# The last down-projection over 384 tokens, then over 128, with the final norm and the output of the 384 beside the 128

### Which function is being tuned?

```python
def rms_norm(x, w):
    xf = x.astype(jnp.float32)
    y = xf * lax.rsqrt(jnp.mean(xf * xf, axis=-1, keepdims=True) + EPS)
    return (y * w.astype(jnp.float32)).astype(x.dtype)

def conv_ffn(h, w_up, conv_w, conv_b, w_down):      # D_FF_2 = 2816, D_MODEL = 1024
    S = h.shape[1]
    u = jnp.einsum('bsd,df->bsf', h, w_up)
    up = jnp.pad(u, ((0, 0), (CONV_WIDTH_2 - 1, 0), (0, 0)))
    u = conv_b + sum(conv_w[j] * up[:, j:j + S] for j in range(CONV_WIDTH_2))
    gate, val = u[..., :D_FF_2], u[..., D_FF_2:]
    return jnp.einsum('bsf,fd->bsd', jax.nn.silu(gate) * val, w_down)

def second_block(x, ...):
    ...
        x = x + conv_ffn(rms_norm(x, ffn_norm_w[l]), w_up[l], conv_w[l], conv_b[l], w_down[l])
    return rms_norm(x, final_norm_w)
```

### Which lines change?

The last stage no longer runs as the others. Each of its four weight groups keeps its own on-chip `w_hi` and `w_lo` (`end_hi`, `end_lo`; two of each are new and lie where `xg_lo`, `up_a` and other finished buffers were). TensorE first makes all eight tiles over tokens 0 to 383, then all eight again over tokens 384 to 511, with the same weights. Within a tile of the first group the order is by pass, then by chunk. The final norm is two norms, `final_a` for the 384 tokens and `final_b` for the 128; the sum of `final_a` on TensorE stands behind the first group over 128 tokens. The scaling and storing of the 384 are spread between the adds of the 128; the 128 are stored in two transfers of four chunks.

```diff
--- before.py
+++ after.py
@@ -84,16 +84,18 @@
 NORMS = {}
 _q = 0
 for _e, (_name, _n) in enumerate([("pre_mix", 8), ("conv_ln", 4), ("post_mix", 8), ("pre_ffn", 8), ("post_ffn", 8),
-                                  ("attn2", 8), ("ffn2", 8), ("final", 8)]):
+                                  ("attn2", 8), ("ffn2", 8), ("final_a", 8), ("final_b", 8)]):
     NORMS[_name] = (_e, _q, _n)
     _q += _n
 
 ADDED_NORMS = ["conv_ln", "ffn2"]
-LAST_BY_PE = {"post_mix": 2, "post_ffn": 2, "final": 2}
+LAST_BY_PE = {"post_mix": 2, "post_ffn": 2, "final_a": 2, "final_b": 2}
 SUM_READ = {"post_mix": ("stat_done", 1), "post_ffn": ("sum_done", "post_mix"), "ffn2": ("sum_done", "post_ffn"),
-            "final": ("stat_done", 2)}
+            "final_b": ("sum_done", "final_a"), "final_a": ("stat_done", 2)}
 
 MADE = {"pre_mix": 0, "conv": 8, "pre_ffn": 12, "attn2": 20, "ffn2": 28}
+
+ENDS = [slice(0, 3 * P), slice(3 * P, S)]
 
 MAGIC = 1.5 * 2.0 ** 23
 TWO_PI = [6.28125, float(np.float32(0.0019350051879882812)), 2 * np.pi - 6.28125 - float(np.float32(0.0019350051879882812))]
@@ -224,6 +226,8 @@
     act_p = [at(f"act_p{s}", 56 + 2 * s, [P, S]) for s in range(2)]
 
     xg_hi, xg_lo = at("xg_hi", 32, [P, DC, S], F32R), at("xg_lo", 48, [P, DC, S], F32R)
+    end_hi = w_hi + [at(f"w_hi_end{s}", kb, [P, 6, 256], F32R) for s, kb in ((2, 48), (3, 64))]
+    end_lo = w_lo + [at(f"w_lo_end{s}", kb, [P, 6, 256], F32R) for s, kb in ((2, 54), (3, 94.5))]
     up_a = [at(f"up_a{s}", 64 + 2 * s, [P, S]) for s in range(2)]
     up_b = [at(f"up_b{s}", 68 + 2 * s, [P, S]) for s in range(2)]
     up_p = [at(f"up_p{s}", 86.5 + 2 * s, [P, S]) for s in range(2)]
@@ -447,8 +451,12 @@
                 stage_loads(st[name])
             for k in range(DC):
                 sp.wait_ge(sem["fin_done"], k + 1)
-                sp.dma_start(out[:, k], y[:, k]).then_inc(sem["out_done"], 16)
-            sp.wait_ge(sem["out_done"], 16 * DC)
+                sp.dma_start(out[:, k, ENDS[0]], y[:, k, ENDS[0]]).then_inc(sem["out_done"], 16)
+            for part in range(2):
+                four = slice(4 * part, 4 * part + 4)
+                sp.wait_ge(sem["fin_done"], DC + 4 * part + 4)
+                sp.dma_start(out[:, four, ENDS[1]], y[:, four, ENDS[1]]).then_inc(sem["out_done"], 16)
+            sp.wait_ge(sem["out_done"], 16 * (DC + 2))
 
 
         @block.tensor
@@ -466,16 +474,16 @@
                 o_ps_read(name)
                 mm(o_ps, ones[:, :], sq_sum[:, :], start=True, stop=True).then_inc(sem["stat_done"], 1)
 
-            def stat_sum_and_last(name):
+            def stat_sum_and_last(name, cols=slice(0, S), into=o_ps):
 
                 e, q0, n = NORMS[name]
                 q1 = q0 + n - LAST_BY_PE[name]
                 pe.wait_ge(sem["sum_done"], q1)
                 o_ps_read(name)
-                mm(o_ps, ones[:, :], sq_sum[:, :], start=True, stop=False)
+                mm(into[:, cols], ones[:, :], sq_sum[:, cols], start=True, stop=False)
                 for q in range(q1, q0 + n):
                     pe.wait_ge(sem["sq_done"], q + 1)
-                    mm(o_ps, ones[:, :], sq[q % 2][:, :], start=False, stop=(q == q0 + n - 1)).then_inc(sem["sum_done"], 1)
+                    mm(into[:, cols], ones[:, :], sq[q % 2][:, cols], start=False, stop=(q == q0 + n - 1)).then_inc(sem["sum_done"], 1)
 
             def stat_chunks(name, into=o_ps, chunks=None):
 
@@ -858,8 +866,32 @@
                     gemm(st["up0"], xg_hi, xg_lo, ready=("made_lo", MADE["ffn2"], 0), beside=lambda: stat_sum("ffn2"))
                 else:
                     gemm(st[f"up{r}"], xg_hi, xg_lo)
-                gemm(st[f"down{r}"], mid_hi, mid_lo, ready=("mid_lo_done", 8 + FC + PART_AT[r], 0))
-            stat_sum_and_last("final")
+                if r < 2:
+                    gemm(st[f"down{r}"], mid_hi, mid_lo, ready=("mid_lo_done", 8 + FC + PART_AT[r], 0))
+
+            dn = st["down2"]
+
+            def end_tile(into, slot, t, side):
+
+                for n, (w, xv) in enumerate(((end_hi, mid_hi), (end_lo, mid_hi), (end_hi, mid_lo))):
+                    for k in range(dn.kc):
+                        if side == 0 and slot == 0 and t == 0 and n == 0:
+                            pe.wait_ge(sem["mid_lo_done"], 8 + FC + PART_AT[2] + k + 1)
+                        last = mm(into, w[slot][:, k, t * P:(t + 1) * P], xv[:, k, ENDS[side]],
+                                  start=(n == 0 and k == 0), stop=(n == 2 and k == dn.kc - 1))
+                return last
+
+            for k in range(4):
+                weights(dn.g0 + k)
+                for t in range(2):
+                    end_tile(bank[2 * (k % 2) + t][:, ENDS[0]], k, t, 0).then_inc(sem["tile_done"], 1)
+            for k in range(4):
+                for t in range(2):
+                    last = end_tile(bank[4 + k][:, P * t:P * t + P], k, t, 1)
+                last.then_inc(sem["tile_done"], 1)
+                if k == 0:
+                    stat_sum_and_last("final_a", ENDS[0], bank[0])
+            stat_sum_and_last("final_b", ENDS[1], bank[2])
 
 
         @block.scalar
@@ -912,31 +944,31 @@
                     act.wait_ge(sem["group_free"], stage.g0 + k)
                 ins_of().then_inc(sem["group_free"], 1)
 
-            def squares(name, of, wait, chunks=None):
+            def squares(name, of, wait, chunks=None, cols=slice(0, S)):
                 e, q0, n = NORMS[name]
                 for c in chunks or range(n):
                     if q0 + c >= 2:
                         act.wait_ge(sem["sum_done"], q0 + c - 1)
                     wait(c)
-                    A(sq[(q0 + c) % 2][:, :], of(c), ACT.Square).then_inc(sem["sq_done"], 1)
-
-            def rstd(width, wait, load=True, dst=rs, src=o_ps):
+                    A(sq[(q0 + c) % 2][:, cols], of(c), ACT.Square).then_inc(sem["sq_done"], 1)
+
+            def rstd(width, wait, load=True, dst=rs, src=o_ps, cols=slice(0, S)):
 
                 if load:
                     nc.scalar.preload_act_table_set("natural_log_exp_and_others")
                 wait()
-                A(ln_ms[:, :], src, ACT.Ln, scale=1.0 / width, bias=scol("eps")).then_inc(sem["ms_done"], 1)
+                A(ln_ms[:, cols], src[:, cols], ACT.Ln, scale=1.0 / width, bias=scol("eps")).then_inc(sem["ms_done"], 1)
                 norms[0] += 1
                 act.wait_ge(sem["ms_done"], norms[0])
-                A(dst[:, :], ln_ms[:, :], ACT.Exp, scale=-0.5).then_inc(sem["rs_done"], 1)
-
-            def norm_rstd(name, width, load=True, dst=rs, src=o_ps):
+                A(dst[:, cols], ln_ms[:, cols], ACT.Exp, scale=-0.5).then_inc(sem["rs_done"], 1)
+
+            def norm_rstd(name, width, load=True, dst=rs, src=o_ps, cols=slice(0, S)):
                 def wait():
                     if name in ADDED_NORMS:
                         act.wait_ge(sem["stat_done"], ADDED_NORMS.index(name) + 1)
                     else:
                         act.wait_ge(sem["sum_done"], NORMS[name][1] + NORMS[name][2])
-                rstd(width, wait, load, dst, src)
+                rstd(width, wait, load, dst, src, cols)
 
             def made(m, dst, shift=None, func=None):
 
@@ -1412,9 +1444,23 @@
                 if r:
                     split_hi(st[f"up{r}"], 1, 1, 0)
                 run(st[f"up{r}"], conv_gated(st[f"up{r}"], r), early=True)
-                run(st[f"down{r}"], squares_after(st["down2"], "final", lambda c: x[:, c, :]) if r == 2
-                    else (lambda i, s, k, ahead: ahead()))
-            norm_rstd("final", D)
+                if r < 2:
+                    run(st[f"down{r}"], lambda i, s, k, ahead: ahead())
+
+            dn = st["down2"]
+            nc.scalar.preload_act_table_set("natural_log_exp_and_others")
+            for k in range(4):
+                if k < 3:
+                    act.wait_ge(raw_full[(k + 1) % 2], 16 * (dn.g0 // 2 + (k + 1) // 2 + 1))
+                    act.wait_ge(sem["tile_done"], 2 * dn.g0)
+                    A(end_hi[k + 1][:, 0:dn.kc, :], raw[(k + 1) % 2][:, 0:dn.kc, :], ACT.Copy).then_inc(sem["w_hi_done"], 1)
+                act.wait_ge(sem["group_free"], dn.g0 + k + 1)
+                squares("final_a", lambda c: x[:, c, ENDS[0]], lambda c: None, [2 * k, 2 * k + 1], ENDS[0])
+            norm_rstd("final_a", D, load=False, src=bank[0], cols=ENDS[0])
+            for k in range(4):
+                act.wait_ge(sem["group_free"], dn.g0 + 4 + k + 1)
+                squares("final_b", lambda c: x[:, c, ENDS[1]], lambda c: None, [2 * k, 2 * k + 1], ENDS[1])
+            norm_rstd("final_b", D, load=False, src=bank[2], cols=ENDS[1])
 
 
         @block.vector
@@ -2074,19 +2120,54 @@
                 if r:
                     split_lo(st[f"up{r}"], 1, 1)
                 run(st[f"up{r}"], conv_gated(st[f"up{r}"], r), early=True)
-                run(st[f"down{r}"], add_to(x, st[f"down{r}"]))
-
-            freed(st["down2"], 3)
+                if r < 2:
```

(52 more changed lines are left out.)

### What did one profiled run look like?

One profiled execution on the slowest core, in us unless ns is written; L12 is line 12 of the kernel. 1 busy time (PEld: TensorE's weight loads), 2 busy tenths in 40 slices (PEclk: granted clock), 3 DMA queues, 4 the chain that ended last, 5 costly groups with the idle time before them and its releaser, 6 DMA issues. The chain is left out here.

```text
span 1425.3 us, 16523 instructions
## 1 busy us (share of the span) xinstructions
PE 1365.1 (96%) x6295; PEld 1117.8 (78%) x6295; DVE 873.0 (61%) x1057; ACT 639.0 (45%) x785; POOL 88.4 (6%) x67
## 2 busy tenths in 40 slices
PE   7999999999799999999997999989999999999997
PEld 4789888877478888888885798668878888888885
DVE  4899988778764423333335648887557645763663
ACT  4334777674453322232224755668545423441332
POOL 0000000002000290000010000000110000000001
PEclk9999999999999999999999999999999999999999
DMA  9434111146424322222221251130122322222221
GB/s 375 188 151 134 60 59 44 49 158 265 177 90 161 126 91 109 95 89 92 100 86 55 89 133 60 45 82 31 59 89 89 116 91 89 93 102 100 89 73 75
DMA packets 27590, 151.70 MB, mean 106 GB/s; under 512 B 3280, under 2 KB 3792, under 8 KB 14608
## 3 DMA queue, kind: packets, MB, share of 16 engines
q1 hardware_dynamic: 27536, 150.97, 29.7%
HBM read 143.88 MB, written 2.10 MB: 102 GB/s over the span
## 5 line engine op out<-in xcount | busy, mean ns | idle before, releaser
L1427 DVE TENSOR_TENSOR w_lo<-raw,w_hi 128x2048 fp32r<-128x2048 f32 (+2 forms) x114 | 251.3, 2205 | 126.8 <-ACT w_hi L877 122.4
L877 ACT ACTIVATE w_hi<-raw 128x2048 fp32r<-128x2048 f32 (+2 forms) x109 | 196.7, 1804 | 114.8 <-PE psum L506 80.6
L506 PE MATMUL psum<-h_hi,w_hi 128*128 128x512 f32 x712 | 179.3, 392 | 1.8 <-DVE w_lo L1427 1.6
L506 PE MATMUL psum<-h_hi,w_lo 128*128 128x512 f32 x712 | 178.1, 390 | 0.0
L506 PE MATMUL psum<-h_lo,w_hi 128*128 128x512 f32 x712 | 177.3, 389 | 0.0
L506 PEld LDWEIGHTS psum<-h_hi,w_hi 128*128 128x128 f32 x712 | 132.0, 188 | 31.2 <-DVE w_lo L1427 4.3
L506 PEld LDWEIGHTS psum<-h_lo,w_hi 128*128 128x128 f32 x712 | 133.6, 188 | 27.8
L506 PEld LDWEIGHTS psum<-h_hi,w_lo 128*128 128x128 f32 x712 | 133.1, 188 | 27.6
L1746 DVE TENSOR_TENSOR act_p<-act_a,psum 128x512 f32<-128x512 f32 x22 | 15.1, 687 | 112.3 <-PE psum L506 111.1
L506 PE MATMUL psum<-xg_hi,w_hi 128*128 128x512 f32 x336 | 83.0, 389 | 0.0
L506 PE MATMUL psum<-xg_lo,w_hi 128*128 128x512 f32 x336 | 83.0, 389 | 0.0
(11 more groups left out here) (345 smaller groups left out, 2207.9 us busy)
## 6 DMA issues: line engine op xcount, KB each, us to landing
raw<-w_ffn_in SPq DMA_DIRECT2D x22, 1024.0 KB, 4.8
raw<-w_up SPq DMA_DIRECT2D x22, 1024.0 KB, 4.8
ada_first<-ada SPq DMA_DIRECT2D x16, 512.0 KB, 11.2
raw<-w_gate SPq DMA_DIRECT2D x8, 1024.0 KB, 4.8
raw<-w_mix_out SPq DMA_DIRECT2D x8, 1024.0 KB, 4.8
raw<-w_ffn_out SPq DMA_DIRECT2D x8, 1024.0 KB, 4.8
raw<-w_down SPq DMA_DIRECT2D x8, 1024.0 KB, 4.8
ada_mid<-ada SPq DMA_DIRECT2D x11, 512.0 KB, 6.0
```

Source lines behind the costliest of these rows:

```text
L506: last = mm(ps, w[slot][:, k, t * P:(t + 1) * P], part(xv, k0 + k), start=first, stop=final)
L877: A(w_hi[slot][:, 0:stage.kc, :], raw[slot][:, 0:stage.kc, :], ACT.Copy).then_inc(sem["w_hi_done"], 1)
L1427: return tt(out_lo, full, high.bitcast(F32), ALU.subtract)
```

### How fast was the old version?

| | before |
|---|---|
| time, median of 3 (lowest to highest) | 1424.93 us (1423.4 to 1425.86) |
| time of the profiled execution | 1427.15 us |
| its span in the trace | 1425.3 us |
| granted TensorE clock, mean | 0.989 of full speed |
| busy: TensorE matmul / weight load / VectorE / ScalarE / GpSimd | 1365.1 / 1117.8 / 873.0 / 639.0 / 88.4 us |
| matmul busy, share of the span | 96% |
| DMA, mean over the span | 106 GB/s |

### What was expected?

TensorE was taken to set the pace in the last down-projection, followed by a tail; 15.2 us more there less 5.8 us of tail gave +9.4 us, so 1434 us, range 1430 to 1438.

### Did it help?

Run time went up by 0.91%.

The changed kernel takes 1438.23 us (median of 4, 1436.72 to 1440.98) where the kernel before, run beside it, takes 1425.39 us: a ratio of 1.0091, 95% interval 1.0066 to 1.0115, so 9 to 16 us slower. The profiled execution took 1437.47 us with a span of 1435.7 us.

What follows compares the result with a forecast made beforehand.

Steps and rivals of the forecast that it cites:

- The second load of the weights: Last down-projection on TensorE: 144 matmuls over 384 columns plus 144 over 128, 0.29 a pair instead of 0.229, 8.8 us more.
- The stand at the first tile: Last down-projection's start: TensorE reaches the sixth chunk of mid_lo after 5 matmuls instead of 30 and stands until 1385.14.
- the work behind the stand: TensorE after 1385.14: 139 x 0.177 (24.6), 144 x 0.109 (15.7) and the norm's 2.0 in line, done at 1427.5, 15 us later.
- The norm within the stream: Three norm matmuls of the 384 tokens on TensorE, about 0.7 us each, estimated from 1.02 for 512 columns: 2.0 us.
- The tail: Behind the last projection matmul to the span's end: with only 128 columns left, 13.0 us becomes about 7.3 us.
- The scaling of `y`: Part of the tail: falls from 5.39 us to about 2.0 us with only 128 columns left.
- The making of `w_hi` and `w_lo` for the next group: Splits of weight groups in the last down-projection: an earlier start in what they need, so they should stay hidden; no cost.

### Why was the prediction wrong?

The direction was right, the size was not: 1434 us was forecast, with a range up to 1438, and 1438.23 was measured.

**What made the kernel slower.** Two costs of about the same size, neither of them paid back by the shorter tail. First, loading every weight tile twice: a matmul over 384 columns takes 0.173 us and one over 128 takes 0.111, 0.284 together, where one over 512 takes 0.227; over 144 of them that is 8.3 us. Second, the order of the first tile: TensorE now waits for the last chunk of `mid_lo` after 5 matmuls instead of 30, stands for 5.1 us, and then runs 15 matmuls at half its clock, which costs 2.4 us more: 7.5 us in all. The norm of the 384 tokens within the stream adds 1.9 us. Against these 17.7 us stand a tail that fell from 13.0 to 7.45 us and a wait of 0.4 us that is now hidden.

- **The second load of the weights, forecast at 8.8 us: right (8.3).** (The forecast's sum itself used 0.177 and 0.109 us a matmul, which makes this term 8.2.) The forecast took 0.11 us for a matmul over 128 columns from older rows of the same kernel, and did not scale it from the 0.227 of 512 columns. That this figure hangs on the weight tile was shown by a run whose matmuls over the 128 tokens load 64 of the 128 weight columns and move the same data: they went from 0.111 to 0.060 us each, and the last stage lost 6.9 us. That run also made half the rows of output, so that it is the load and not the output is argued, not shown. Cutting the tokens 256 and 256, with as many matmuls, made a pair 0.240 us. The Trainium skill, page "TensorE: Matmul & The Clock Gate", section "LDWEIGHTS (loading the stationary operand)", puts the ns of a load at its columns divided by 1.2, which gives estimates of 107 for 128 columns and 53 for 64. The measured distances of 111 and 60 ns lie just above both.
- **The stand at the first tile, forecast until `mid_lo` is done: right (5.1 us).** Against the forecast of 5.89 us from the first matmul to that chunk the trace has 5.95.
- **The step that failed: the work behind the stand was costed at the full clock.** The forecast had 139 matmuls of 0.177 us from the end of the stand on. In the trace the granted clock fell while TensorE stood, and was 0.50 (1.2 GHz) for 4.95 us behind it. The 31 matmuls left of the first group took 7.77 us instead of 5.37. With this term of 2.4 us the sum goes from +9.4 to +11.8, which is what the last stage grew by in the traces. That it closes so well is in part luck, since smaller errors cancel: 139 matmuls over 384 columns were put 0.5 us too high, 144 over 128 columns 0.3 too low, and the tail 0.15 too low. The kernel before with nothing but this order, over 512 tokens, shows both parts: a stand of 4.66 us, a clock of 0.50 behind it, 6.6 us more in the last stage, 1.0040 (1.0026 to 1.0053) in time. The Trainium skill, page "TensorE: Matmul & The Clock Gate", section "Part 1: The HAM clock gate", names 1.2 GHz as the clock of an idle array and 2.4 of a busy one. The traces agree with both levels (0.50 and 1.00).
- **The norm within the stream, forecast at 2.0 us: right (1.9). The tail, forecast at 7.3 us: right (7.45).** Its parts as the forecast lists them (2.0, 2.5 and 2.6) add up to 7.1, not 7.3. The scaling of `y` was put at 2.0 and took 2.19 us.
- **The making of `w_hi` and `w_lo` for the next group was forecast to stay hidden: true, but only by the slow first group.** With the first group in its old order the stand shrank to 0.56 us and the clock stayed at 1.00, but TensorE waited 2.54 us for the second group's `w_lo`: the change had put ScalarE's table load of 1.28 us ahead of the rounding of that group. That run gave back 3.8 us of the last stage and not the 6.5 to 7 that had been expected of it. With the table load behind the rounding as well the wait was 1.12 us, and the kernel took 1431.96 us, 1.0042 (1.0027 to 1.0056) of the time before: still slower, since the second load and the norm (10.2 us) are more than the 5.6 us of the tail, and waits of 0.56 and 1.12 us remain. Nor did `w_lo` have the earlier start that the forecast gave it: in this run it was done 8.34 us after the first matmul of the stage, as before, while 36 matmuls over 384 columns take only 6.2 us.
- **What is left open.** The medians differ by 12.8 us, the last stages by 11.8. Where that stage begins varied over 6 us between runs of programs that are alike up to there, so this last microsecond is within the scatter, and the 0.2 us by which the range was missed means little by itself. The missing term of 2.4 us does not depend on it. How short a stand leaves the clock alone was not measured in steps: stands of 4.7 to 5.2 us brought 0.50 in each of four kernels, and cost 1.7 to 2.7 us over the 31 matmuls behind them; those of 1.1 and 2.5 us did not, in one trace each. That 2.5 us is safe does not follow: in the kernel before with the new order the clock had fallen 2.1 us after the end of the last matmul.

### What carries over to other kernels?

Dividing a stream of matmuls along its moving columns costs the second load of every weight, and a piece of 128 columns (0.111 us) costs hardly less than one of 256 (0.120 us); weigh that against the tail it shortens before writing it. When a loop is rewritten, keep the order that lets TensorE work while its last operand is being made, and when a stand appears cost the matmuls behind it at the clock that the trace grants there. A wait that vanishes uncovers the next: look at what stands in the chain behind it, down to a load of ScalarE's table.

### What did the runs show of the hardware that was not expected?

After a stand of 4.91 us TensorE's granted clock was 0.50 for 4.95 us of unbroken matmuls; after one of 2.54 us it was still 1.00. In the four traces with a long stand the clock fell 2.1 to 3.7 us after the end of the last matmul ahead of it, and came back 3.7 to 5.6 us behind the stand. At full clock the distance between matmuls was 0.227 us for 512 columns, 0.173 for 384 and 0.120 for 256, a straight line of 0.053 us for each 128 columns. That line would give 0.067 us at 128 columns; measured was 0.111 us with a full weight tile and 0.060 us with half of one, which is below the line, so the line holds for full tiles only.
